# A gated delta net: beta taken out of the inverted matrix, no w matrix, shared products, and one transposed product fewer

**Profile.** One profiled execution on the slowest core, in us unless ns is written; L12 is line 12 of the kernel. 1 busy time (PEld: TensorE's weight loads), 2 busy tenths in 40 slices (PEclk: granted clock), 3 DMA queues, 4 the chain that ended last, 5 costly groups with the idle time before them and its releaser, 6 DMA issues.

```text
span 1813.6 us, 25634 instructions
## 1 busy us (share of the span) xinstructions
PE 1696.4 (94%) x9272; PEld 971.4 (54%) x9272; DVE 861.0 (47%) x2513; ACT 280.8 (15%) x645; POOL 112.4 (6%) x115
## 2 busy tenths in 40 slices
PE   5999998999999999988999888878999999999996
PEld 2664576544444444435776877756544444444443
DVE  3206425455545554435672664335445554555444
ACT  2134313100100010003112112102100010001001
POOL 0000001000000000000000322000100000000000
PEclk9999789999999999998999899779999999999998
DMA  9967853699999999994331000033889999999993
GB/s 390 335 257 298 319 209 134 228 421 419 420 419 417 409 419 420 419 406 168 124 132 70 1 1 1 3 150 121 307 338 419 419 420 411 407 419 419 420 420 135
DMA packets 81235, 528.08 MB, mean 291 GB/s; under 512 B 13104, under 2 KB 13632, under 8 KB 20400
## 3 DMA queue, kind: packets, MB, share of 16 engines
q1 hardware_dynamic: 68256, 496.14, 67.0%
q0 software_dynamic: 9024, 20.03, 3.0%
q10 hardware_dynamic: 3824, 10.20, 1.6%
HBM read 533.04 MB, written 5.86 MB: 297 GB/s over the span
## 4 chain that ended last, share of the span: by engine, by line
PE 84%; DMA 8%; DVE 4%; issue 2%; ACT 1%; POOL 0%; SPq 0%; ACTq 0%; DVEq 0%
PE ps L665 21%; PE ps L463 14%; PE ps L709 12%; PE ps L692 11%; DMA ring<-in_wexp 4%; DMA arena<-in_wexp 3%; PE ps L649 3%; PE ps L426 3%; PE ps L612 2%; DVE arena L1267 2%; PE ps L922 1%; PE ps L435 1%; PE ps L925 1%; PE ps L443 1%; PE ps L532 1%
## 5 line engine op out<-in xcount | busy, mean ns | idle before, releaser
L1273 DVE SCALAR_TENSOR_TENSOR x<-ps,mod,x 128x256 f32<-128x256 f32 (+1 forms) x1024 | 329.1, 363 | 189.3 <-PE ps L709 120.3
L665 PE MATMUL ps<-arena 128*32 128x512 f32 (+2 forms) x1456 | 309.1, 609 | 8.4 <-DMA arena<-in_wexp 8.3
L709 PE MATMUL ps<-arena 128*128 128x288 f32 x960 | 264.8, 417 | 6.4 <-DVE x L1273 4.2
L709 PEld LDWEIGHTS ps<-arena 128*128 128x128 f32 x960 | 172.0, 189 | 139.6 <-issue 94.2
L665 PE MATMUL ps<-ring,arena 128*64 128x512 f32 (+1 forms) x976 | 211.4, 597 | 2.1 <-DMA arena<-in_wexp 2.1
L463 PE MATMUL ps<-h,ring 128*128 128x288 f32 x768 | 196.5, 417 | 2.1 <-ACT h L1022 2.1
L463 PEld LDWEIGHTS ps<-h,ring 128*128 128x128 f32 x768 | 149.0, 195 | 45.5 <-issue 4.2
L665 PEld LDWEIGHTS ps<-arena 128*32 128x32 f32 (+2 forms) x1456 | 92.6, 128 | 150.7 <-issue 150.2
L1267 DVE TENSOR_TENSOR arena<-ps,arena 128x256 f32<-128x256 f32 (+6 forms) x153 | 56.1, 373 | 211.5 <-issue 171.6
L692 PE MATMUL ps<-ring,arena 128*64 128x512 f32 (+2 forms) x624 | 134.4, 620 | 11.2 <-DMA ring<-in_wexp 11.2
L1590 DVE COPY arena<-ps 128x512 f32<-128x512 f32 x60 | 41.5, 692 | 172.2 <-PE ps L692 167.0
(11 more groups left out here) (273 smaller groups left out, 1640.1 us busy)
## 6 DMA issues: line engine op xcount, KB each, us to landing
arena<-in_wexp SPq DMA_DIRECT2D x210, 1024.0 KB, 23.3
ring<-in_wexp SPq DMA_DIRECT2D x180, 1024.0 KB, 23.1
ring<-in_wmod SPq DMA_DIRECT2D x48, 1024.0 KB, 9.6
ring<-in_win SPq DMA_DIRECT2D x26, 1024.0 KB, 4.9
ring<-in_wout SPq DMA_DIRECT2D x8, 1024.0 KB, 4.8
h_rows<-arena ACTq DMA_DIRECT2D x4, 512.0 KB, 2.6
x<-in_x ACTq DMA_DIRECT2D x1, 1152.0 KB, 16.1
out_y<-h SPq DMA_DIRECT2D x2, 576.0 KB, 2.8
```

What stands on the lines that cost most here:

```text
L665: last = mm(ps[2][w, :], xgT[:, r % 2, 4 * q + k, w], unit(("gu", l, s0 + i, q))[:, k * 512:(k + 1) * 512], start=(q == 0 and k == 0), sto ...
L709: mm(ps[ADD_BANKS[c]][:, 0:T], yb[:, r % 2, c * 128:(c + 1) * 128], onehot[:, r % 2, :], start=True, stop=True).then_inc(sem["add_ps"], 1)
L1273: return V.scalar_tensor_tensor(out=o, in0=a, scalar=s, in1=b, op0=op0, op1=op1)
```

**Timings so far.**

- time, median of 3 runs: 1816.58 us (1815.54 to 1818.2)
- span of the profiled execution: 1813.6 us
- PE busy, weight loads: 94%, 54%
- DVE, ACT, POOL busy: 47%, 15%, 6%
- three tiles and scan: about 1001 to 1178 us
- granted clock, 999 to 1061.3 us: 0.92
- granted clock, 1061.3 to 1121 us: 0.94
- granted clock, 1121 to 1151.5 us: 0.68
- granted clock, 1151.5 to 1180 us: 0.86
- DMA from 999 to 1121 us: 1 GB/s

**Task.**

```python
def chunk_gated_delta(q, k, v, g, beta, S0):
    G = jnp.cumsum(g, axis=-1)
    L = causal(exp(G[..., :, None] - G[..., None, :]))
    kb = k * beta[..., None]
    M = strict(einsum('nbhid,nbhjd->nbhij', kb, k) * L) + eye(C)
    rhs = concatenate([v * beta[..., None], kb * exp(G)[..., None]], axis=-1)
    X = triangular_solve(M, rhs)
    u, w = X[..., :DV], X[..., DV:]
    A_qk = einsum('nbhid,nbhjd->nbhij', q, k) * L
    q_dec = q * exp(G)[..., None]
    k_dec = k * exp(G[..., -1:] - G)[..., None]
    s_dec = exp(G[..., -1])
    def step(S, xs):
        v_new = u_c - w_c @ S
        o_c = q_c @ S + a_c @ v_new
        S = S * d_c + k_c.T @ v_new
        return S, o_c
```

**Patch.** With a lower triangular N = A diag(beta), the inverse of I + diag(beta) A times diag(beta) is diag(beta) times the inverse of I + N. So beta becomes a scale per row (partition) of the transposed matrix, taken from a small column tile, and the products that spread beta along the columns go. The inverse T alone is kept, in the tile that held w. In the scan, v_new = beta (T (v - exp(G) k S)): k S is a product with k itself, and T is applied inside the scan. k k^T and k q^T of a head come from one matrix product of 256 columns. At the last level only the inverse's own product is made. The steps of the scan are put in another order, and the next tile waits for the final subtraction alone.

```diff
-                    bg, bb, bk, bq, btk, btv = FIRST_BANKS[g]
+                    bg, bkq, btk, btv = FIRST_BANKS[g]
...
-                        pe.wait_ge(sem["batch"], n)
+                        pe.wait_ge(sem["xfin"], n)
...
                     for a, hd in enumerate(hs):
-                        mm(blk(bb)[0:P, a, :], btm[0:P, j, hd:hd + 1].broadcast_to([P, P]), ident[0:P, 0:P],
-                           start=True, stop=True)
+                        last = mm(pair(bkq[a // 2])[0:P, a % 2, :, :], kf[:, hd, t0:t0 + P],
+                                  qk[:, :, hd * T + t0:hd * T + t0 + P], start=True, stop=True)
+                    last.then_inc(sem["kk_ps"], 1)
                     if g:
                         pe.wait_ge(sem["ldif"], n)
-                    for a, hd in enumerate(hs):
-                        mm(blk(bk)[0:P, a, :], kf[:, hd, t0:t0 + P], kf[:, hd, t0:t0 + P], start=True, stop=True)
-                    if g:
-                        pe.wait_ge(sem["nmat"], 2 * n)
-                    for a, hd in enumerate(hs):
-                        last = mm(blk(bq)[0:P, a, :], kf[:, hd, t0:t0 + P], qf[:, hd, t0:t0 + P], start=True, stop=True)
-                    last.then_inc(sem["kk_ps"], 1)
+                        pe.wait_ge(sem["nmat"], 5 * n)
...
                         for a in range(4):
-                            mm(blk(2 * g)[0:P, a, :], u_(xbuf[:, g, :])[:, a, :], u_(ybuf[:, g, :])[:, a, :],
-                               start=True, stop=True)
-                        for a in range(4):
-                            last = mm(blk(2 * g + 1)[0:P, a, :], u_(ybuf[:, g, :])[:, a, :], u_(xbuf[:, g, :])[:, a, :],
+                            last = mm(blk(XZ_BANKS[g])[0:P, a, :], u_(ybuf[:, g, :])[:, a, :], u_(xbuf[:, g, :])[:, a, :],
                                       start=True, stop=True)
+                        if lv < LEV_N[j] - 1:
+                            for a in range(4):
+                                last = mm(blk(DZ_BANKS[g])[0:P, a, :], u_(xbuf[:, g, :])[:, a, :],
+                                          u_(ybuf[:, g, :])[:, a, :], start=True, stop=True)
                         last.then_inc(sem["z_ps"], 1)
-                for g in range(2):
-                    pe.wait_ge(sem["xd"], STEP0[j] + 2 * LEV_N[j] - 1 + g)
-                    pe.wait_ge(sem["tk_sb"], 2 * (j + 1))
-                    for a in range(4):
-                        mm(ps[4 + 2 * g][0:P, a * 128:(a + 1) * 128], u_(xbuf[:, g, :])[:, a, :],
-                           vbe[0:P, g, a * 128:(a + 1) * 128], start=True, stop=True)
-                    for a in range(4):
-                        last = mm(blk(5 + 2 * g)[:, a, :], kbe[0:P, g, a * 128:(a + 1) * 128], u_(xbuf[:, g, :])[:, a, :],
-                                  start=True, stop=True)
-                    last.then_inc(sem["u_ps"], 1)
...
             def from_state(n):
...
-                pe.wait_ge(sem["s_new"], n - 1)
+                pe.wait_ge(sem["vn"], n - 1)
+                if j == 1:
+                    pe.wait_ge(sem["s_new"], n - 3)
                 for a, hd in enumerate(hs):
-                    last = mm(ps[3 * (n % 2)][0:P, a * 128:(a + 1) * 128], h[:, hd, t0:t0 + P], st[:, hd, :],
+                    last = mm(ps[3 * (n % 2)][0:P, a * 128:(a + 1) * 128], kf[:, hd, t0:t0 + P], st[:, hd, :],
                               start=True, stop=True)
...
+            def solve(n):
+                j, t0, P, st, ob, hs = chunk(n)
                 if n >= 2:
-                    pe.wait_ge(sem["vn"], n - 1)
+                    pe.wait_ge(sem["resid"], n - 1)
+                else:
+                    pe.wait_ge(sem["xfin"], 6)
+                for a, hd in enumerate(hs):
+                    last = mm(ps[3 * (n % 2)][0:P, a * 128:(a + 1) * 128], h[0:P, hd, t0:t0 + P], vrow(j)[0:P, hd, :],
+                              start=True, stop=True)
+                last.then_inc(sem["xr_ps"], 1)
+            def update(n):
+                pe.wait_ge(sem["vn"], n + 1)
+                if n >= 2:
+                    pe.wait_ge(sem["s_new"], n - 1)
...
+            solve(0)
+            solve(1)
+            update(0)
+            from_state(2)
+            update(1)
+            from_state(3)
+            solve(2)
+            solve(3)
+            update(2)
+            from_state(4)
+            update(3)
+            from_state(5)
+            solve(4)
+            solve(5)
+            update(4)
+            update(5)
...
-                for g in range(2):
-                    act.wait_ge(sem["u_ps"], 2 * j + g + 1)
-                    L(A(uu[0:P, j, 4 * g:4 * g + 4, :], ps[4 + 2 * g][0:P, :].rearrange("p (h v) -> p h v", h=4), ACT.Copy),
-                      "act")
-                    L(A(h[:, 4 * g:4 * g + 4, t0:t0 + P], blk(5 + 2 * g), ACT.Copy), "batch")
...
-                    L(tt(f(nbuf[:, g, :]), pb(bk), f(lbuf[:, g, :]), ALU.mult))
-                    L(tt(f(nbuf[:, g, :]), f(nbuf[:, g, :]), pb(bb), ALU.mult), "nmat")
-                    L.go(tt(att(j)[0:P, hsl, :], pb(bq), f(lbuf[:, g, :]), ALU.mult), "nmat")
+                    for a in range(2):
+                        L.go(tt(f(nbuf[:, g, :])[:, 2 * a:2 * a + 2, :], two(bkq[a])[:, :, 1, :],
+                                f(lbuf[:, g, :])[:, 2 * a:2 * a + 2, :], ALU.mult), "nmat")
+                    dve.wait_ge(sem["nmat"], 5 * n + 2)
+                    L.go(tt(f(nbuf[:, g, :]), f(nbuf[:, g, :]), btm[0:P, j, hsl].unsqueeze(2).broadcast_to([P, 4, P]),
+                            ALU.mult), "nmat")
+                    for a in range(2):
+                        L.go(tt(att(j)[0:P, 4 * g + 2 * a:4 * g + 2 * a + 2, :], two(bkq[a])[:, :, 0, :],
+                                f(lbuf[:, g, :])[:, 2 * a:2 * a + 2, :], ALU.mult), "nmat")
...
-                    L.go(tt(kbe[0:P, g, :].rearrange("p (h d) -> p h d", h=4), tk(btk), bc(begc), ALU.mult))
-                    L.go(tt(kdec[0:P, j, hsl, :], tk(btk), bc(kdcol), ALU.mult))
-                    L(tt(vbe[0:P, g, :].rearrange("p (h d) -> p h d", h=4), tk(btv), bc(btm), ALU.mult), "tk_sb")
+                    L.go(tt(kdec[0:P, j, hsl, :], tk(btk), kdcol[0:P, j, hsl].unsqueeze(2).broadcast_to([P, 4, 128]),
+                            ALU.mult))
+                    L(V.tensor_copy(vrow(j)[0:P, hsl, :], tk(btv)), "tk_sb")
...
+                    if m >= STEP0[j] + 2 * LEV_N[j] - 2:
+                        L.go(tt(h[0:P, 4 * g:4 * g + 4, t0:t0 + P], f(xbuf[:, g, :]), pb(XZ_BANKS[g]), ALU.subtract),
+                             "xfin")
+                        continue
...
+            def residue(n):
+                dve.wait_ge(sem["ks_ps"], n - 1)
+                L(tt(uu[0:P, j, hsl, :], got, by_head(egcol), ALU.mult))
+                L(tt(vrow(j)[0:P, hsl, :], vrow(j)[0:P, hsl, :], uu[0:P, j, hsl, :], ALU.subtract), "resid")
+            def new_rows(n):
+                dve.wait_ge(sem["xr_ps"], n + 1)
+                L(tt(uu[0:P, j, hsl, :], got, by_head(btm), ALU.mult), "vn")
```

More of the change, by code:

```diff
@@ L32 @@
 LEVELS = [1, 2, 4, 8, 16, 32, 64]
-FIRST_BANKS = [(0, 1, 2, 3, 4, 5), (6, 7, 0, 1, 2, 3)]
+FIRST_BANKS = [(0, (1, 2), 3, 4), (5, (6, 7), 0, 1)]
+Y_BANKS, XZ_BANKS, DZ_BANKS = (5, 2), (6, 3), (7, 4)
 LEV_N = [7, 7, 5]
@@ L165 @@
  padc cc cacc csilu lsq lss lrms qk_n gb_ps gb_e ldif lexp nmat kk_ps tk_ps tk_sb um
- y_ps y_sb z_ps xd u_ps batch ws_ps vn o_ps su_ps s_new o_sb osq oss on
+ y_ps y_sb z_ps xd xfin ks_ps resid xr_ps vn o_ps su_ps s_new o_sb osq oss on
  dve act passed""".split()
@@ L242, in build @@
     cv = carver(place)
-    qf, kf, vf, zf = (cv(HC, T) for _ in range(4))
+    qk = cv(2, HC * T)
+    qf, kf = (qk[:, a, :].rearrange("p (h t) -> p h t", h=HC) for a in range(2))
+    vf, zf = cv(HC, T), cv(HC, T)
     kdec = cv(3, HC, 128)
@@ L252, in build, with vrow @@
     SQ0 = place[0]
-    nbuf, xbuf, dbuf, ybuf, ubuf, kbe, vbe, egb = (cv(2, 512) for _ in range(8))
+    nbuf, xbuf, dbuf, ybuf, ubuf, egb = (cv(2, 512) for _ in range(6))
+    vrow2 = cv(HC, 128)
     sqb = arena[:, SQ0:SQ0 + 16 * T].rearrange("p (c x) -> p c x", c=16)
     kdcol = cv(3, 8)
-    gtm, btm, spt, gcol, glast, begc = (cv(3, 8) for _ in range(6))
+    gtm, btm, spt, gcol, glast, egcol = (cv(3, 8) for _ in range(6))
     spw = cv(6, 24)
     sdec = cv(3, HC)
+    def vrow(j):
+        return vrow2 if j == 2 else ycat[:, :, j * 128:(j + 1) * 128]
     def att(t):
@@ L869, in _ @@
                 blk = lambda b: ps[b][:, 0:4 * P].rearrange("p (h i) -> p h i", h=4)
+                pair = lambda b: ps[b][:, 0:4 * P].rearrange("p (h q i) -> p h q i", h=2, q=2)
                 u_ = lambda buf: four(buf, P)[0:P]
@@ L905, in _ @@
                     for a in range(4):
-                        last = tr(blk(6 + g)[0:P, a, :], u_(ybuf[:, g, :])[:, a, :], ident[0:P, 0:P])
+                        last = tr(blk(Y_BANKS[g])[0:P, a, :], u_(ybuf[:, g, :])[:, a, :], ident[0:P, 0:P])
                     last.then_inc(sem["y_ps"], 1)
```

(125 more changed lines are left out.)

**Estimate beforehand.** The chain of waits through PE between layer 1's in- and out-projections was taken as the bound, with almost no DMA. Savings of 11.8 + 8.3 + 3.5 less 1.5 gave 22.1 us, so 1794.5 us, range 1788 to 1802.

**Effect.** Change in run time: -1.1%.

The changed kernel takes 1797.01 us (median of 4, 1795.79 to 1797.15), the kernel before 1817.39 us (median of 4, 1815.54 to 1822.15). The ratio is 0.9886, 95% interval 0.9872 to 0.9901: some 20 us faster. The profiled executions span 1795.1 and 1813.6 us, 18.5 us apart.

The account below looks back on a forecast made before the run.

Parts of the forecast that it names:

- the ends of the tiles: Seams of the two 128-row tiles: 2.6 us in place of 8.5, 11.8 saved; third tile's end: 8.3 saved.
- One term, the scan: Scan: 26 interleaved groups of 0.89 us, with end waits and slow start about 27 us; costs 1.5 over 25.6.
- Starts of the tiles: Level 1: second half waits for three DVE operations of 0.6 us; two groups lose one each; 1.2 per tile, 3.5 saved.
- the dropped beta products: First tile: the dropped beta broadcast gives about 1 us.
- the split VectorE operations: Split DVE operations take back the about 1 us that the dropped beta broadcast gives.
- the slow start: Start of the scan: slow as seen in its first row, counted with end waits in about 27 us.
- thinner seams holding the clock down through the levels: Levels: a group takes 1.71 instead of 0.89 us, about 4 us on each of ten levels, some 1835 us; slower 0.02.

**Why the prediction was right, and where it was off.**

The kernel was forecast at 1794.5 us, between 1788 and 1802, and took 1797.01. The largest terms came out by the mechanism that the forecast gave: the ends of the tiles paid 20.3 us where 20.1 were forecast. One term, the scan, missed by 3.4 us.

**The main cause: the serial end of each tile went.** Before, a tile ended with two products per head for u and w (the finished inverse applied to beta v and to the scaled k) and their copies by ScalarE, and the next tile waited for those copies. Now the next tile waits for one subtraction. In the trace the stretch from the last level's first product to the next tile's first product fell from 8.53 to 2.62 us in tile 0 and from 8.52 to 2.62 in tile 1, and the one ahead of the scan from 9.97 to 1.45: 20.3 us in all. With the u and w products, their copies and the wait put back on the changed kernel, the stage grew by 17.45 us and the time rose to 1813.83 us (ratio to the kernel before 0.9976, 0.9966 to 0.9985). The ends of the tiles took 4.3, 4.3 and 7.9 us more in that run; the last is dear because its products run at half clock, 1.72 to 1.85 us for a group of four where the first tile's take 0.89 to 0.98. Another 1.2 us came in the third tile's start, where a group ran at half clock too. What is left of the 20.3 us, some 1.6 in each 128-row tile and 0.6 in the third, fits the transposed product left out at the last level (two groups of 0.89 us); that part was not run alone.

**It is the place on the chain that paid, not PE's busy time.** PE's busy time fell by 17.5 us, nearly as much as the span, which invites the reading that every product taken away pays its own duration. Two runs deny it. With twelve extra products at the start of each 128-row tile, where PE idled for over 3 us, PE was busy 46.40 us of tile 0 in place of 43.81, and the tile took 53.04 us where it had taken 53.31. Tile 1 went from 53.01 to 52.44, but there the clock rose with the extra products and PE's busy time stayed at 43.6 us, so it says little on this. With the products that spread beta put back, PE was busy 45.12 us of tile 1 in place of 43.69, and the tile took 53.02 us, 0.01 more; the three tiles together took 0.84 us more and the kernel's time was 1796.05 us. So taking beta out of the inverted matrix bought under 1 us by itself on PE; its worth is that u and w no longer have to be made at the end of a tile. Making k k^T and k q^T in one product saved no PE time either: a group of four with 256 columns takes 1.73 us, and the two groups that it replaces took 0.89 each.

**Starts of the tiles: the sum was right, its split in part by luck.** Forecast were 3.5 us, 1.2 in each tile from one VectorE operation of 0.6 us less per group of heads in level 1; measured were 3.78 (1.46, 0.76 and 1.56 in the three tiles). In the third tile the chain has these operations at 1.20 and 1.19 us where it had 1.80 and 1.79, as forecast. In the other two, level 1 gave only half, 0.63 and 0.77 us from its first product to its second half's product, because other VectorE operations changed their length with what GpSimd did at the time. One multiply of tile 1 took 0.69 us before, just behind GpSimd's work, and 1.11 after, beside it (start, us, engine, line, operation):

```profile
1081.09 0.69 DVE L1267 TENSOR_TENSOR arena<-arena 128x512 f32<-128x512 f32 x1
...
1074.89 1.11 DVE L1287 TENSOR_TENSOR arena<-arena 128x512 f32<-128x512 f32 x1
```

Tile 0 got another 0.84 us ahead of level 1, where the forecast had put the dropped beta products (about 1) and the split VectorE operations (about 1 back) at nothing together; with the beta products put back alone, tile 0 took 0.44 us more and the third tile 0.39. VectorE sets the pace here: in tile 1, products that ran at 1.16 us a group instead of 3.92 for two, thanks to the extra work ahead of them, still left the tile only 0.57 us shorter.

**The scan: the term that was mis-sized.** It was forecast to go from 25.6 to about 27 us and took 30.43. The count was right: 26 groups of four products, about 23.1 us at full clock, one after the other with no wait of note, so the three VectorE steps per chunk were hidden by the new order as assumed. What was missing is a second stretch at half clock. The forecast counted the slow start alone (in the changed kernel the first two groups of solves take 3.66 us, where two take 1.86 later); but behind the sample's 32-row products the granted clock fell to 0.50, that is 1.2 of 2.4 GHz, with PE busy for 4.00 of 4.00 us. With the sample's solves and updates made over 128 rows of other tiles' data, the waits and order being the same, the clock stayed at 1.00 in that stretch and the scan took 27.08 us, the forecast's figure; that kernel's four executions took 1788.45 to 1793.21 us, where the changed kernel's four took 1795.79 to 1797.15, but of the 5.9 us between the two profiled ones 2.8 lie behind the scan. The kernel before had such a stretch too, where a group took up to 1.71 us, so it could have been seen ahead and priced:

```profile
1168.00:1172.00 4.00, 3.53 (x20) 3.42 (x20) 1.38 (x4) 0.28 (x1) 0.00 (x0) 0.67 0.00 0
```

The 0.67 is the granted clock, on average over these 4 us.

The Trainium skill ("TensorE: Matmul & The Clock Gate", section "What's actually happening") says that the clock is set by how busy PE has been recently. The trace agrees on the two levels, 0.50 and 1.00; it shows PE fully busy in the sense of the profile while the clock fell, so the profile's busy share does not tell when it will.

The risk that was named, thinner seams holding the clock down through the levels, did not come: the products of a level take 0.89 us a group after as before.

What stays open: what it is in the 32-row products that goes with the clock's fall (their rows or, in the solves, the columns of their weights), why the slow stretch in the scan lasted from about 1143 to 1150 us in one execution and from 1142 to 1155 in another with the same scan (34.04 us in place of 30.43), and the 1 to 3 us by which the time behind the scan differs between kernels that are the same there.

**What to carry to other kernels.**

Where a chain of short products on several engines limits a stage, price a removed product by whether the next link waited for it: 16 products and their copies at a tile's end cost 4.3 us per 128-row tile, while 12 in an idle stretch cost nothing. Here, algebra that took the last products and their copies out of each tile's end, and moved what was still needed of them into a later part where other work covers the waits, was worth 20.3 us, less 4.8 for the longer scan; the beta products, taken from a place where most of their time was covered, were worth under 1. Once such a part is products back to back, its time is PE's, so look in the trace at the granted clock of that part before summing at the full rate.

**What the runs showed of the hardware.**

The granted clock fell to 0.50 with PE busy without a gap, behind products over 32 rows, and stayed at 1.00 with 128-row products in their place (19 and 38 instructions in the same 4 us). The scan with 32-row products took 30.1 to 30.4 us in three traces and 34.0 in a fourth, 27.1 with 128 rows.

VectorE's time for one multiply with both inputs in SBUF depends on GpSimd. In the run with twelve extra products per 128-row tile, while GpSimd was masking (its work from 1064.98 lasts 7.52 us) and after it, VectorE took:

```profile
1066.07 0.72 DVE L1290 TENSOR_TENSOR arena<-cst,arena 128x512 f32<-128x512 f32 x1
...
1068.39 1.75 DVE L1290 TENSOR_TENSOR arena<-arena 128x512 f32<-128x512 f32 x1
...
1071.20 0.68 DVE L1290 TENSOR_TENSOR arena<-ps,arena 128x512 f32<-128x512 f32 x1
...
1072.52 0.69 DVE L1290 TENSOR_TENSOR arena<-arena 128x512 f32<-128x512 f32 x1
```

The second and last rows are the same operation, for the two groups of heads: 1.75 us beside GpSimd and 0.69 without. The third, with an input in PSUM, takes 0.68 while GpSimd works. The first has both inputs in SBUF too and takes 0.72 beside GpSimd, so not every such operation is stretched; GpSimd's own five operations there take between 1.27 and 1.71 us for the same shape. The Trainium skill ("SBUF — State Buffer", section "Who interferes with whom") says that such an operation contends with GpSimd's reads when both its inputs are in SBUF; the trace agrees, with the delay on one operation and not on the other.
